# A decoder trunk's last down projection over 14 chunks: from plain products to seven products of 7 chunks

## What was changed

The last down pass goes through the same seven products as the other passes, with a depth of 7 chunks instead of 11. Its operand sums are made by VectorE in the last ups (rows of the units 7 to 13), its weight sums during the pass. The final rows are no longer kept in three areas by pieces of columns, but whole, in three areas that are dead by then (8 rows where the normalized input was, 6 behind the operand sums, 2 where their residual rows lie). The first two residual rows load into an area of their own during the ups, and four more at the end of the ups. The squares move to another place, and the final stores gather row pieces from the whole rows: five per piece of columns (4, 4, 4, 2 and 2 rows), where there were four of 4 rows.

```diff
+    def xd_at(h, m, l=0):
+        if l and h and m < 2:
+            return EPO + 5632 + T * m
         return HBO + 78 + T * ((m + 2 * h) % 4)
...
+    def last_at(m):
+        return T * m if m < 8 else EPO + 5376 + T * (m - 8) if m < 14 else xd_at(1, m)
...
     def x3(p, m):
-        return X3[p][:, m, :]
+        return fv(last_at(m), T)[:, PIECES[p][0]:PIECES[p][1]]
+    def ep(l, h, i, k):
+        return EP[7 * i + k if l and h else 11 * i + k]
...
     def depth(w):
-        return 8 if w[0] in ("P", "U") else 11
+        return 8 if w[0] in ("P", "U") else 7 if w[1] and w[2] else 11
...
                 if p == 0:
-                    e.wait_ge(s.dve_done, at["acs", l, h, n - 3])
+                    e.wait_ge(s.dve_done, at["acs", l, h, n - 1 if l and h else n - 3])
...
-                      lambda k: AC[:, k, 512:1024], lambda k: EP[22 + k], ends, late=2 if p == 0 else 0)
+                      lambda k: ep(l, h, 1, k), lambda k: AC[:, k, 512:1024], lambda k: ep(l, h, 2, k), ends,
+                      late=2 if p == 0 and not (l and h) else 0)
...
-                        first(("dn", l, 2 * p + x), 0, 14, lambda k: v[:, x, k, :], lambda k, a, b: AC[:, k, a:b])
-                        rest(("dn", l, 2 * p + x), 0, 14, lambda k: v[:, x, k, :], lambda k, a, b: AC[:, k, a:b])
...
                 for p in range(8):
-                    if l and h or ("D", l, h, p) == TURN:
+                    if ("D", l, h, p) == TURN:
                         down_by_rows(h, p)
                     else:
                         down(h, p)
...
             def row_sums_ac(u):
                 h, j = divmod(u, 22)
-                n = 11
+                n = 7 if l and h else 11
                 to = AC[:, j, :]
-                if j == n - 1 and not (l and h):
+                if j == n - 1:
                     own()
+                    tt(ep(l, h, 0, 0), AC[:, 0, 512:1024], AC[:, 0, 0:512], SUB)
+                    tt(ep(l, h, 0, 1), AC[:, 1, 512:1024], AC[:, 1, 0:512], SUB)
-                if j >= n and not (l and h):
+                if n <= j < 2 * n:
                     i = j - n
                     lo, hi = AC[:, i, :], to
                     own()
+                    tt(ep(l, h, 1, i), hi[:, 512:1024], ep(l, h, 0, i), SUB, "t2", l, h)
                     tt(lo[:, 512:1024], lo[:, 512:1024], hi[:, 512:1024], SUB)
                     own()
+                    tt(ep(l, h, 2, i), hi[:, 0:512], ep(l, h, 1, i), SUB)
                     if i < n - 2:
                         nx = AC[:, i + 2, :]
+                        tt(ep(l, h, 0, i + 2), nx[:, 512:1024], nx[:, 0:512], SUB)
...
                 e.wait_ge(s.act_done, at["u3", w])
+                if last:
+                    own()
+                tt(two(to, 512, 512), two(frm, 512, 512), kept, ADD, "u23", w)
                 own()
+                x01, x11 = fv(to + 512, 512), fv(to + T + 512, 512)
                 tt(x11, pq("C", w), x11, ADD, "c22", w)
...
+                if l and h:
+                    e.wait_ge(s.pe_done, at["wuse", ("D", 1, 0, 7)])
+                    x1_last(0)
+                    x1_last(1)
...
-            for m in range(0, 16, 4):
-                e.wait_ge(s.dve_done, at["y", p, m + 3])
-                e.dma_start(out=y_out[p][:, n * m:n * m + 4 * n],
-                            in_=X3[p][:, m:m + 4, :].rearrange("p c t -> p (c t)")).then_inc(s.y_landed, 16)
+            for m, k in ((0, 4), (4, 4), (8, 4), (12, 2), (14, 2)):
+                e.wait_ge(s.dve_done, at["y", p, m + k - 1])
+                e.dma_start(out=y_out[p][:, n * m:n * (m + k)].rearrange("p (c t) -> p c t", c=k),
+                            in_=last_rows(m, k, *PIECES[p])).then_inc(s.y_landed, 16)
```

More of the change, by code:

```diff
@@ L194, in build_nc, with xd, two, last_rows @@
     assert SQO + 3 * T + 512 <= NW
-    SQE = [bv(HBO + 256 * i, 512) for i in range(4)]
+    SQE = [bv(8848 + 256 * i, 512) for i in range(4)]
     ONESE = bv(o_ + 904, 128)
-    X3 = [XF, fv(EPO, 5440).rearrange("p (c t) -> p c t", c=16), fv(EPO + 5440, 4048).rearrange("p (c t) -> p c t", c=16)]
-    def xd_at(h, m):
+    def xd_at(h, m, l=0):
+        if l and h and m < 2:
+            return EPO + 5632 + T * m
         return HBO + 78 + T * ((m + 2 * h) % 4)
[L203 to L208, removed]
+    def xd(h, m, l=0):
+        return fv(xd_at(h, m, l), T)
+    def two(at_, a, n):
+        return fv(at_, 2 * T).rearrange("p (x t) -> p x t", x=2)[:, :, a:a + n]
+    def last_at(m):
+        return T * m if m < 8 else EPO + 5376 + T * (m - 8) if m < 14 else xd_at(1, m)
+    def last_rows(m, n, a, b):
+        return fv(last_at(m), n * T).rearrange("p (x t) -> p x t", x=n)[:, :, a:b]
     def x3(p, m):
-        return X3[p][:, m, :]
+        return fv(last_at(m), T)[:, PIECES[p][0]:PIECES[p][1]]
+    def ep(l, h, i, k):
+        return EP[7 * i + k if l and h else 11 * i + k]
     SSO = {"f0": ACO + 6 * T, "f1": ACO + 6 * T, "m1": SQO, "y": SQO}
@@ L278, in summed @@
         n = depth(w)
+        if i == 4 and n == 7:
+            return bv(SWO + 1344, n * 128).rearrange("p (k n) -> p k n", k=n)
         if i == 4:
@@ L285, in sums_23 @@
         n = depth(w)
-        a21 = SLO[SLOT[w]] + 128 * n
+        a21 = SLO[SLOT[w]] + 64 * (22 if w[0] == "D" else 16)
         pair = bv(SWO, 4 * (a21 - SWO)).rearrange("p (x k) -> p x k", x=2)[:, :, 0:n * 128]
@@ L765, in down @@
                 if p == 0:
-                    e.wait_ge(s.dve_done, at["acs", l, h, n - 3])
+                    e.wait_ge(s.dve_done, at["acs", l, h, n - 1 if l and h else n - 3])
                 b = 4 * (p % 2)
                 seven(w, (b + 1, b, b + 2), lambda k: AC[:, k, 0:512], lambda k: AC[:, n + k, 0:512],
-                      lambda k: AC[:, n + k, 512:1024], lambda k: EP[k], lambda k: EP[11 + k],
-                      lambda k: AC[:, k, 512:1024], lambda k: EP[22 + k], ends, late=2 if p == 0 else 0)
+                      lambda k: AC[:, n + k, 512:1024], lambda k: ep(l, h, 0, k),
+                      lambda k: ep(l, h, 1, k), lambda k: AC[:, k, 512:1024], lambda k: ep(l, h, 2, k), ends,
+                      late=2 if p == 0 and not (l and h) else 0)
                 at["wuse", w] = P.n
@@ L778, in down_by_rows @@
                 for x in range(2):
[L779 to L794, removed]
-                        first(("dn", l, 2 * p + x), 0, 14, lambda k: v[:, x, k, :], lambda k, a, b: AC[:, k, a:b])
-                        rest(("dn", l, 2 * p + x), 0, 14, lambda k: v[:, x, k, :], lambda k, a, b: AC[:, k, a:b])
+                    both = summed(w, 1 + x)
+                    ps = qslot("dn", l, 2 * p + x)
+                    for k in range(22):
+                        i = e.matmul(ps, v[:, x, k, :], AC[:, k, 0:512], start=k == 0, stop=k == 21)
+                    P.done(i, "q", "dn", l, 2 * p + x)
+                    ps = pslot("dn", l, 2 * p + x)
+                    e.wait_ge(s.dve_done, at["s%d" % (1 + x), w])
+                    for k in range(22):
+                        lhs = both[:, k - 11, :] if k > 10 else v[:, x, k, :]
+                        e.matmul(ps[:, 0:512], lhs, AC[:, k, 512:1024], start=k == 0, stop=k == 21)
+                        i = e.matmul(ps[:, 512:593], v[:, x, k, :], AC[:, k, 1024:T], start=k == 0, stop=k == 21)
+                    P.done(i, "p", "dn", l, 2 * p + x)
                 at["wuse", w] = P.n
@@ L1253, in scalar_program @@
                 last_tap(44 * h + 42)
-                if not (l and h):
-                    first_copy(("D", l, h, 0))
+                first_copy(("D", l, h, 0))
                 last_tap(44 * h + 43)
@@ L1289, in scalar_program @@
                     w = ("D", l, h, p)
-                    if l and h:
-                        break
                     if w != TURN and p:
                         first_copy(w)
-                    if p:
+                    if p and not (l and h):
                         rows_out((2 * p - 2, 2 * p - 1))
@@ L1804, in row_sums_ac @@
                 h, j = divmod(u, 22)
-                n = 11
+                n = 7 if l and h else 11
                 to = AC[:, j, :]
-                if j == n - 1 and not (l and h):
+                if j == n - 1:
                     own()
-                    tt(EP[0], AC[:, 0, 512:1024], AC[:, 0, 0:512], SUB)
-                    tt(EP[1], AC[:, 1, 512:1024], AC[:, 1, 0:512], SUB)
-                if j >= n and not (l and h):
+                    tt(ep(l, h, 0, 0), AC[:, 0, 512:1024], AC[:, 0, 0:512], SUB)
+                    tt(ep(l, h, 0, 1), AC[:, 1, 512:1024], AC[:, 1, 0:512], SUB)
+                if n <= j < 2 * n:
                     i = j - n
@@ L1814, in row_sums_ac @@
                     own()
-                    tt(EP[11 + i], hi[:, 512:1024], EP[i], SUB, "t2", l, h)
+                    tt(ep(l, h, 1, i), hi[:, 512:1024], ep(l, h, 0, i), SUB, "t2", l, h)
                     tt(lo[:, 512:1024], lo[:, 512:1024], hi[:, 512:1024], SUB)
                     own()
```

(54 more changed lines are left out.)

## The program it belongs to

```python
for l in range(DEPTH):
    ...
    h, st = causal_dwconv(rmsnorm(x, norm_ffn[l]) @ ffn_up[l], past_ffn[l], ffn_dw[l])
    h_g, h_v = jnp.split(h, 2, axis=-1)
    x = x + (jax.nn.silu(h_g) * h_v) @ ffn_down[l]      # 5632 x 2048
y = rmsnorm(x, norm_final)
```

## Baseline

| | before |
|---|---|
| time, median of 3 | 3821.83 us |
| profiled execution: its time, its span | 3812.75 us, 3811.2 us |
| TensorE matmul busy | 3687.8 us (97%) |
| VectorE busy | 2530.5 us (66%) |
| ScalarE busy | 1240.4 us (33%) |
| last down pass on TensorE, from 3623.0 to 3728.9 us | matmul busy 104.51 of 105.90 us, VectorE 31.16, ScalarE 3.65 |
| final phase, from 3728.9 to 3811.0 us | matmul busy 69.09 of 82.10 us, VectorE 49.62, ScalarE 28.54 |
| mean granted clock in the two | 1.00 and 0.95 |

### Its profile

One profiled execution on the slowest core, in us unless ns is written; L12 is line 12 of the kernel. 1 busy time (PEld: TensorE's weight loads), 2 busy tenths in 40 slices (PEclk: granted clock), 3 DMA queues, 4 the chain that ended last, 5 costly groups with the idle time before them and its releaser, 6 DMA issues.

```text
span 3811.2 us, 64012 instructions; the slowest of 8 cores (3802.0 to 3811.2 us)
## 1 busy us (share of the span) xinstructions
PE 3687.8 (97%) x23523; PEld 1848.2 (48%) x23953; DVE 2530.5 (66%) x3167; ACT 1240.4 (33%) x2089; POOL 149.0 (4%) x279
## 2 busy tenths in 40 slices
PE   7999999999999999999999999999999999999998
PEld 3444454544444455544444444545444444445544
DVE  5988745444688836886579895454437886478825
ACT  3212322223355403554322222222233552055502
POOL 0000000000000000000000000000000000000000
PEclk9999999999999999999999999999999999999999
DMA  9425244447544485445773334443484445754464
GB/s 226 89 53 91 36 90 79 74 78 192 127 83 82 105 201 125 84 81 134 188 156 74 62 56 72 81 79 74 98 222 83 84 79 141 190 101 87 78 165 129
DMA packets 89183, 412.56 MB, mean 108 GB/s; under 512 B 9904, under 2 KB 25520, under 8 KB 62512
## 3 DMA queue, kind: packets, MB, share of 16 engines
q0 software_dynamic: 40624, 272.91, 39.5%
q1 hardware_dynamic: 27936, 83.66, 7.0%
q10 hardware_dynamic: 20320, 51.87, 3.7%
HBM read 620.38 MB, written 60.91 MB: 179 GB/s over the span
## 4 chain that ended last, share of the span: by engine, by line
PE 79%; DVE 13%; issue 5%; DMA 1%; ACT 1%; SPq 0%; DVEq 0%; ACTq 0%
PE PS L570 41%; PE PS L383 11%; PE PS L374 11%; DVE AR L1346 7%; DVE AR L1343 5%; PE PS L384 2%; PE PS L668 2%; PE PS L662 2%; PE PS L476 2%; PE PS L638 1%; PE PS L738 1%; PE PS L832 1%; DMA AR<-xp 1%; PE PS L760 1%; PE PS L656 0%
## 5 line engine op out<-in xcount | busy, mean ns | idle before, releaser
L570 PE MATMUL PS<-AR 128*128 128x512 bf16 x8461 | 1889.9, 379 | 50.4 <-DVE AR L1343 31.9
L570 PEld LDWEIGHTS PS<-AR 128*128 128x128 bf16 x8715 | 840.3, 98 | 1041.7 <-issue 60.3
L1343 DVE TENSOR_TENSOR AR<-AR 128x512 bf16<-128x512 bf16 (+14 forms) x1261 | 1013.5, 827 | 326.3 <-ACT AR L1102 204.8
L1343 DVE TENSOR_TENSOR AR<-PS,AR 128x512 f32<-128x512 f32 (+10 forms) x840 | 577.2, 702 | 825.6 <-ACT AR L1102 301.3
L1346 DVE SCALAR_TENSOR_TENSOR AR<-AR 128x1137 f32<-128x1137 f32 (+6 forms) x954 | 928.4, 1013 | 86.0 <-ACT AR L1177 39.3
L383 PE MATMUL PS<-AR 128*128 128x512 bf16 x2587 | 695.2, 382 | 7.9 <-DVE AR L1365 3.1
L374 PE MATMUL PS<-AR 128*128 128x512 bf16 x2532 | 598.6, 384 | 36.8 <-DVE AR L1365 18.5
L384 PE MATMUL PS<-AR 128*128 128x81 bf16 (+2 forms) x2672 | 535.6, 201 | 4.6
L383 PEld LDWEIGHTS PS<-AR 128*128 128x128 bf16 x2672 | 260.9, 98 | 330.3 <-issue 16.0
L374 PEld LDWEIGHTS PS<-AR 128*128 128x128 bf16 x2608 | 247.8, 99 | 325.9 <-issue 43.7
L1177 ACT ACTIVATE AR<-AR 128x1137 f32<-128x1137 f32 x176 | 219.1, 1245 | 186.7 <-DVE AR L1343 178.0
(11 more groups left out here) (145 smaller groups left out, 1648.6 us busy)
## 6 DMA issues: line engine op xcount, KB each, us to landing
AR<-wb POOLq DMA_DIRECT2D x152, 1024.0 KB, 7.7
AR<-wb POOLq DMA_DIRECT2D x22, 2048.0 KB, 16.5
x_d<-AR ACTq DMA_DIRECT2D x80, 552.5 KB, 11.3
AR<-x_d SPq DMA_DIRECT2D x80, 552.5 KB, 5.7
AR<-wd POOLq DMA_DIRECT2D x24, 1408.0 KB, 13.0
AR<-wr POOLq DMA_DIRECT2D x48, 256.0 KB, 5.6
AR<-x SPq DMA_DIRECT2D x16, 552.5 KB, 6.8
AR<-wd POOLq DMA_DIRECT2D x8, 896.0 KB, 9.0
```

The costliest lines, as they stand in the source:

```text
L570: i = e.matmul(ps, lhs(k), rhs(k), start=fresh and k == 0, stop=k == n - 1, skip_group_check=True)
L1343: return D.done(e.tensor_tensor(out=out, in0=in0, in1=in1, op=op), *name)
```

## Expected

TensorE was taken to bound the kernel where the change acts; the last down pass gives back 8 us, operand sums cost up to 3: -8 + 3 = -5, 3817 us. Range 3810 to 3824 us, with chance 0.74 of within 0.2%.

## Timing with the edit

The edit hardly moved the run time (+0.34%).

The changed kernel is slower: over the runs that are compared it takes 1.0034 times as long as the kernel before (95% interval 1.0021 to 1.0047), which is 13 us of 3821.59 (8 to 18). The runs that are compared took 3833.01 to 3838.42 us. Its plain median, 3862.09 us, also holds runs in which the cores of one die showed a lower clock; the comparison leaves those out.

A forecast was written before the change was run, and what follows sets the result against it.

The forecast's parts named there:

- The stores were taken as nothing: Final phase: its matmuls stay, and stores in shorter pieces with a last store half as large cost nothing.
- the ways to the other side: Waits add up in pass and ups, short store pieces lengthen the tail several us: near 3830 us; 0.06 slower by over 0.2%.
- What a long matmul costs, and how many are saved: Last down pass: 0.213 us per long matmul, 49 instead of 56 per pair, so 11.6 us a pair without waits.
- The chain that makes each pair wait: Last down pass: ScalarE's copy and VectorE's two additions outlast TensorE's 2.7 us of matmuls; some 0.35 us wait per pair.
- The first pair: Start of the last down pass: three waits behind the ups' last taps and silu, 2 us as an estimate.
- The operand sums in the last ups: Last ups: TensorE waits for VectorE's subtractions, four in five units and three in two; 2.2 to 3.0 us lost.

## Review

### Why the prediction was wrong

The measured outcome is 13 us slower than before, where 5 us faster was forecast. Its main cause is the shape of the final stores. The change keeps whole rows, so the last scaling leaves the pieces of columns with gaps between rows, and each store of the second and third piece goes out in pieces of 1,360 or 1,012 bytes instead of runs of 5,440 and 4,048. The stores then reach 130 to 140 GB/s and are still running 17 to 21 us after VectorE has finished, instead of 3. Writing the same values to areas without gaps, with nothing else changed, cut that tail to 2.8 to 3.4 us on every core; giving the kernel before the same short pieces alone raised its tail from 3.0 us to between 7.4 and 18.3 us and its time by 0.48% (0.17 to 0.78).

- **The stores were taken as nothing. This step failed.** The prediction said that stores in shorter pieces, with a last store half as large, cost nothing. They cost 16 us. A lengthened tail stood among the ways to the other side, as "several us" beside worse waits; it alone decided the sign. In the profile before, the last 3.0 us were already stores alone, so whatever slows them lengthens the kernel in full. The second and third piece of columns are 128 x 16 x 593 x 4 bytes, 4.9 MB: 19 us at the 261 GB/s that the stores before averaged in their last 8 us, gaps included, and 35 us at 140 GB/s, a difference of 16 (an estimate from these two rates).
- **What a long matmul costs, and how many are saved: right.** The forecast for a pair without waits was 49 x 0.213 + 28 x 0.042 = 11.6 us. With VectorE's addition of the fifth product moved ahead of the two copied results, which took the waits away, a pair took 11.62 us.
- **The chain that makes each pair wait: right in kind, too small.** The prediction found that a copy on ScalarE and two additions on VectorE outlast the 28 short and 7 long matmuls in front of the last product, and put 0.35 us on it. The trace shows idle times of 0.60 to 0.69 us, and a pair takes 12.4 us, 0.78 more than the 11.62 without waits, where 12.0 was forecast. The additions keep their lengths (1.23 and 0.69 us); the steps between the engines are longer than in the pass that was used as a model: the 512-column addition begins 2.36 us after the end of the seventh product, and it was 2.29 there, and the product starts 0.26 us after it ends where the sum counted nothing. The work in front of it was also shorter: in the run without waits the 28 short matmuls took 1.04 us and not 1.2. The added wait of VectorE for its own last result was not tested by itself.
- **The first pair: 2 us of waits forecast, 1.25 and 1.52 us measured,** the first for a copy on ScalarE, the second for an addition on VectorE; the second fell to 0.19 us when the addition was moved ahead. Together with the other seven pairs the pass gave back 3.9 us where 8 were forecast.
- **The operand sums in the last ups: right in kind, too small.** Forecast were 2.2 to 3.0 us, measured 3.8. A unit with four subtractions waits 0.42 us by the trace but takes 13.86 instead of 13.27 us, so the idle time printed is not all of what a wait costs. A long matmul is printed with 0.38 us, but the next one normally starts 0.21 us after it; a wait is printed from the end of the 0.38, so the lost overlap of 0.17 us comes on top (0.42 + 0.17 = 0.59). And the two units with three subtractions, taken as free at the lower end of the forecast, lost 0.25 us each.

So the parts come to +3.8 us in the last ups, -3.9 in the pass, -0.3 in the final phase and +16.1 in the tail. Without the short pieces the change would have broken even: its saving in the pass was the size of its cost in the ups. With both the short pieces and the wait for the addition taken out, the kernel took 0.9956 (0.9931 to 0.9982) times as long as the one before; by its stages it is some 7 us shorter, the upper end of that interval; the rest is cores that came 20 us late in more runs of the kernel before.

Two statements of the Trainium skill bear on the stores. Its page "DMA: Bandwidth & Descriptors", in the table under "Specifications", puts the least transfer for line rate at 512 bytes. Here 1,360-byte pieces, well above it, ran at 130 GB/s while 1,536-byte ones reached 369, so the measurement decides: a size above the page's figure was not enough for these stores. The same page, under "How a descriptor splits into AXI transactions", says that the first transaction of a descriptor which does not start at a multiple of 256 bytes begins at the multiple below, and that the unused bytes in front cost time as well. If that holds for what is written as for what is fetched, the direction agrees, as 1,360-byte pieces laid at multiples of 512 bytes went at 220 GB/s. The size does not: at most one more transaction than the six of an aligned 1,360-byte piece is a sixth (an estimate from that page), and the rate changed by two thirds.

### What to carry to other kernels

When a change moves where results are kept, look at what it does to the last stores: the length of the unbroken run in both places, and, where the runs are short, at which addresses they begin. Unbroken runs of 5,440 and 4,048 bytes kept the tail at 3 us though they do not begin at multiples of 512 bytes either. Time how long the queue works after the last compute instruction, because all that is lost there is lost at full price: 16 us here, with TensorE less busy than before. And when a scheme's products get shorter, redo the chain of copies and additions between them; here the order of two additions was worth 6.7 us, more than the scheme's net gain.

### What the runs showed of the hardware

- A store's cost per piece did not follow its size: 1,360-byte pieces went at 98 per us (782 in 8 us, queue full), 1,536-byte ones at 240 per us while under way (369 GB/s). The same 1,360 bytes went at 168 per us when the pieces were laid at multiples of 512 bytes in memory, which also changed the distance between partitions. The other end of the transfer was the same in all three: rows 4,420 bytes apart on chip, so it was not that side that made the difference. Why the rest of the gap stays was not separated.
- The 1,012-byte pieces of the change went faster per piece than its 1,360-byte ones: 737 in the 4 us from 3818 to 3822, 184 per us. At the end of VectorE's work, at 3813.25, the queue was still busy with 1,360-byte pieces, so the tail is the rest of those and all of the 1,012-byte ones behind them.

```profile
DMA packets 737, 0.73 MB, mean 183 GB/s; under 512 B 18, under 2 KB 737, under 8 KB 737
```

- The tail of short pieces varied from core to core: in the kernel before with short pieces 16 to 18 us on six cores, but 7.4 and 12.5 us on cores 2 and 3, of which one came to its last scaling 21 us later than the other. The page "HBM Reference" of the Trainium skill, under "Specifications (TRN2)", says that the two cores of a pair share their memory's bandwidth. Less overlap between the two would fit both, but the profiles do not give the cores a common clock, and no run tested it.
- A printed wait of 0.63 us cost TensorE 0.78 us (a pair of 12.40 against 11.62 us), and one of 0.42 us cost 0.59 us (a unit of 13.86 against 13.27 us).
